# Layer 0 projections as three products of rounded halves, with the rotation tables loaded one stage earlier

### What does this kernel compute?

```python
def modulate(x, shift, scale):
    return x * (1 + scale) + shift
...
def window_gqa_mixer(h, hc, w_in, w_out, sink, rope, with_ctx_out):
    ...
    def project(t):
        n = t.shape[1]
        q, k, v = jnp.split(t @ w_in, [A_Q_COLS, A_Q_COLS + A_KV_COLS], axis=-1)
        return (q.reshape(B, n, A_KV_HEADS, A_GROUP, A_HEAD_DIM),
                k.reshape(B, n, A_KV_HEADS, A_HEAD_DIM),
                v.reshape(B, n, A_KV_HEADS, A_HEAD_DIM))

    q, k, v = project(h)
    qc, kc, vc = project(hc)
    q = apply_axial_rope(q, rope)
    k = apply_axial_rope(k, rope)
```

### What was edited?

The transposing stage writes its modulated tile to a float32 buffer `h`. ScalarE then rounds the whole tile to the type `float32r` (`hT_hi`), and VectorE subtracts the rounded tile from the exact one (`hT_lo`). The projection stage does the same to every weight tile. Each float32 product becomes three products of `float32r` parts that are summed in the same PSUM bank: high with high, high with low, low with high. The block that loads the rotation tables stands ahead of the transposing stage now.

```diff
@@ def stage_transposed(nc, dr, const, hT_hi, hT_lo, layer):
+        h = [st.sb(f"h{b}", [P, KD, P]) for b in range(2)]
...
                 def out(i, b, s):                                   # ScalarE
                     act.wait_ge(ps_full[b], i + 1)
+                    act.wait_ge(h_split[b], i + 1)
                     for k in range(0, KD // 2):
-                        last = nc.scalar.activation(hT[:, k, bass.ds((i * 2 + b) * P, P)], ps[b][:, k * P:(k + 1) * P],
+                        last = nc.scalar.activation(h[b][:, k, :], ps[b][:, k * P:(k + 1) * P],
                                                     ACT.Identity, bias=shift[:, s, k:k + 1], scale=scale1[:, s, k:k + 1])
                     last.then_inc(ps_free_a[b], 1)
+                    act.wait_ge(ps_free_a[b], i + 2)
+                    act.wait_ge(ps_free_v[b], i + 2)
+                    nc.scalar.activation(hT_hi[:, :, bass.ds((i * 2 + b) * P, P)], h[b][:, :, :], ACT.Copy).then_inc(h_rounded[b], 1)
...
                 def out(i, b, s):                                   # VectorE
                     dve.wait_ge(ps_full[b], i + 1)
+                    dve.wait_ge(h_split[b], i + 1)
                     for k in range(KD // 2, KD):
-                        last = nc.vector.tensor_scalar(hT[:, k, bass.ds((i * 2 + b) * P, P)], ps[b][:, k * P:(k + 1) * P],
+                        last = nc.vector.tensor_scalar(h[b][:, k, :], ps[b][:, k * P:(k + 1) * P],
                                                        scale1[:, s, k:k + 1], shift[:, s, k:k + 1], ALU.mult, ALU.add)
                     last.then_inc(ps_free_v[b], 1)
+                    dve.wait_ge(h_rounded[b], i + 1)
+                    tile = bass.ds((i * 2 + b) * P, P)
+                    nc.vector.tensor_tensor(hT_lo[:, :, tile], h[b][:, :, :], hT_hi[:, :, tile], ALU.subtract).then_inc(h_split[b], 1)
@@ def stage_window_qkv(nc, io, dr, const, hT_hi, hT_lo, v_all):      # SP
-                        sp.wait_ge(ps_full[2], 2 * i + b - 1)
+                        sp.wait_ge(w_split[b], i)
                         load(i, b)
                         store(i - 1, b)
@@ TensorE
-                        pe.wait_ge(w_in[b], 16 * i + 16)
+                        pe.wait_ge(w_split[b], i + 1)
                         for n, (at, size) in enumerate(N_CUTS):
                             pe.wait_ge(copied[n], 2 * i + b + 1)
                             for k in range(KD):
-                                last = nc.tensor.matmul(ps[n][:, 0:size], w[b][:, k, :], hT[:, k, at:at + size],
-                                                        start=(k == 0), stop=(k == KD - 1))
+                                nc.tensor.matmul(ps[n][:, 0:size], w_hi[b][:, k, :], hT_hi[:, k, at:at + size], start=(k == 0), stop=False)
+                                nc.tensor.matmul(ps[n][:, 0:size], w_hi[b][:, k, :], hT_lo[:, k, at:at + size], start=False, stop=False)
+                                last = nc.tensor.matmul(ps[n][:, 0:size], w_lo[b][:, k, :], hT_hi[:, k, at:at + size], start=False, stop=(k == KD - 1))
...
-                        last = nc.tensor.matmul(ps[t % 3][:, 0:A_KV * A_HD], hT[:, k, t * P:(t + 1) * P], wv[:, k, :],
-                                                start=(k == 0), stop=(k == KD - 1))
+                        nc.tensor.matmul(v_out, hT_hi[:, k, tokens], wv_hi[:, k, :], start=(k == 0), stop=False)
+                        nc.tensor.matmul(v_out, hT_hi[:, k, tokens], wv_lo[:, k, :], start=False, stop=False)
+                        last = nc.tensor.matmul(v_out, hT_lo[:, k, tokens], wv_hi[:, k, :], start=False, stop=(k == KD - 1))
@@ ScalarE: rounds the weights of both buffers first, then those of the next pair after each chunk's copies
+                def round_w(i, b):
+                    act.wait_ge(w_in[b], 16 * i + 16)
+                    nc.scalar.activation(w_hi[b][:, :, :], w[b][:, :, :], ACT.Copy).then_inc(w_rounded[b], 1)
@@ VectorE: the same order
+                def rest_w(i, b):
+                    dve.wait_ge(w_rounded[b], i + 1)
+                    nc.vector.tensor_tensor(w_lo[b][:, :, :], w[b][:, :, :], w_hi[b][:, :, :], ALU.subtract).then_inc(w_split[b], 1)
@@ program
-                hT = lq.sb("hT", [P, KD, TALL])
-                stage_transposed(nc, dr, const, hT, 0)
+                hT_hi, hT_lo = (lq.sb(n, [P, KD, TALL], F32R) for n in ("hT_hi", "hT_lo"))
                 tables = constants(lq, ["rot_a", "cos_a", "sin_a"])
-                stage_window_qkv(nc, io, dr, lambda n: tables[n][:, :], hT, v_all)
+                stage_transposed(nc, dr, const, hT_hi, hT_lo, 0)
+                stage_window_qkv(nc, io, dr, lambda n: tables[n][:, :], hT_hi, hT_lo, v_all)
```

More of the change, by code:

```diff
@@ L329, in _, with stage_transposed @@
                         last.then_inc(used, 1)
-def stage_transposed(nc, dr, const, hT, layer):
+def stage_transposed(nc, dr, const, hT_hi, hT_lo, layer):
     with Stage(nc, f"tr{layer}") as st:
         x = [st.sb(f"x{b}", [P, D]) for b in range(2)]
+        h = [st.sb(f"h{b}", [P, KD, P]) for b in range(2)]
         shift = st.sb("shift", [P, 2, KD])
@@ L341, in stage_transposed @@
         x_in, ps_full, ps_free_a, ps_free_v = (st.sems(n, 2) for n in ("x_in", "ps_full", "ps_free_a", "ps_free_v"))
+        h_rounded, h_split = st.sems("h_rounded", 2), st.sems("h_split", 2)
         m_in, m_ready = st.sem("m_in"), st.sem("m_ready")
@@ L401, in _ @@
                     dve.sem_inc(ps_free_v[b], 1)
+                    dve.sem_inc(h_split[b], 1)
                 dve.wait_ge(m_in, 64)
@@ L407, in out, with stage_window_qkv @@
                     dve.wait_ge(ps_full[b], i + 1)
+                    dve.wait_ge(h_split[b], i + 1)
                     for k in range(KD // 2, KD):
-                        last = nc.vector.tensor_scalar(hT[:, k, bass.ds((i * 2 + b) * P, P)], ps[b][:, k * P:(k + 1) * P],
+                        last = nc.vector.tensor_scalar(h[b][:, k, :], ps[b][:, k * P:(k + 1) * P],
                                                        scale1[:, s, k:k + 1], shift[:, s, k:k + 1], ALU.mult, ALU.add)
                     last.then_inc(ps_free_v[b], 1)
+                    dve.wait_ge(h_rounded[b], i + 1)
+                    tile = bass.ds((i * 2 + b) * P, P)
+                    nc.vector.tensor_tensor(hT_lo[:, :, tile], h[b][:, :, :], hT_hi[:, :, tile], ALU.subtract).then_inc(h_split[b], 1)
                 halves(dve, out)
 N_CUTS = [(0, BANK), (BANK, BANK), (2 * BANK, CTX)]
-def stage_window_qkv(nc, io, dr, const, hT, v_all):
+def stage_window_qkv(nc, io, dr, const, hT_hi, hT_lo, v_all):
     with Stage(nc, "qkv") as st:
         w = [st.sb(f"w{b}", [P, KD, P]) for b in range(2)]
+        w_hi, w_lo = ([st.sb(f"{n}{b}", [P, KD, P], F32R) for b in range(2)] for n in ("w_hi", "w_lo"))
         wv = st.sb("wv", [P, KD, A_KV * A_HD])
+        wv_hi, wv_lo = (st.sb(n, [P, KD, A_KV * A_HD], F32R) for n in ("wv_hi", "wv_lo"))
         raw = [st.sb(f"raw{b}", [P, SEQ]) for b in range(2)]
@@ L431, in stage_window_qkv @@
         w_in, cos_ready, out_ready, stored = (st.sems(n, 2) for n in ("w_in", "cos_ready", "out_ready", "stored"))
+        w_rounded, w_split = st.sems("w_rounded", 2), st.sems("w_split", 2)
+        wv_rounded, wv_split = st.sem("wv_rounded"), st.sem("wv_split")
         ps_full, copied = (st.sems(n, 3) for n in ("ps_full", "copied"))
@@ L483, in _ @@
                                              start=True, stop=True).then_inc(rot_full[n], 1)
-                pe.wait_ge(wv_in, 16)
+                pe.wait_ge(wv_split, 1)
                 for t in range(NT_ALL):
@@ L490, in _ @@
                     for k in range(KD):
-                        last = nc.tensor.matmul(ps[t % 3][:, 0:A_KV * A_HD], hT[:, k, t * P:(t + 1) * P], wv[:, k, :],
-                                                start=(k == 0), stop=(k == KD - 1))
+                        v_out, tokens = ps[t % 3][:, 0:A_KV * A_HD], slice(t * P, (t + 1) * P)
+                        nc.tensor.matmul(v_out, hT_hi[:, k, tokens], wv_hi[:, k, :], start=(k == 0), stop=False)
+                        nc.tensor.matmul(v_out, hT_hi[:, k, tokens], wv_lo[:, k, :], start=False, stop=False)
+                        last = nc.tensor.matmul(v_out, hT_lo[:, k, tokens], wv_hi[:, k, :], start=False, stop=(k == KD - 1))
                     last.then_inc(v_full, 1)
@@ L498, in _, with copies @@
                     act.sem_inc(copied[n], 1)
-                with act.Fori(0, PAIRS) as i:
-                    for b in range(2):
[L501 to L508, removed]
+                def round_w(i, b):
+                    act.wait_ge(w_in[b], 16 * i + 16)
+                    nc.scalar.activation(w_hi[b][:, :, :], w[b][:, :, :], ACT.Copy).then_inc(w_rounded[b], 1)
+                def copies(i, b):
+                    act.wait_ge(cos_ready[b], i + 1)
+                    for n in range(2):
+                        act.wait_ge(rot_full[n], 2 * i + b + 1)
```

(41 more changed lines are left out.)

### What did one profiled run look like?

How to read it: one execution, slowest core, us unless ns; L and a number is a source line. 1 busy time by engine, 2 the same in 40 slices (tenths; PEclk the granted TensorE clock), 3 DMA queues, 4 the chain that set the end, 5 groups by cost and what they waited for, 6 DMA issues and landing times. The chain is left out here.

```text
span 3963.8 us, 37650 instructions
## 1 busy us (share of the span) xinstructions
PE 3206.6 (81%) x13602; PEld 1519.8 (38%) x13602; DVE 1275.4 (32%) x1889; ACT 763.0 (19%) x1332; POOL 495.5 (12%) x390
## 2 busy tenths in 40 slices
PE   4499799979828999995197888888887839999990
PEld 0155566654423333331153444444443423333330
DVE  0211244433350000003622666666663340000006
ACT  0100222221101111111122333333331101111112
POOL 0011000001210000001300222222221200000004
PEclk8699899989859999997598999999998959999995
DMA  9621232233219999983500000000003239999955
GB/s 387 242 69 55 54 105 93 83 137 137 85 57 382 372 390 386 360 336 135 189 32 18 8 11 11 11 11 10 8 6 140 95 152 391 381 382 395 368 201 190
DMA packets 180553, 681.39 MB, mean 172 GB/s; under 512 B 40944, under 2 KB 67824, under 8 KB 157648
## 3 DMA queue, kind: packets, MB, share of 16 engines
q1 hardware_dynamic: 149696, 607.60, 39.7%
q0 software_dynamic: 13104, 37.76, 2.7%
q10 hardware_dynamic: 17584, 33.77, 2.4%
HBM read 588.00 MB, written 106.27 MB: 175 GB/s over the span
## 5 line engine op out<-in xcount | busy, mean ns | idle before, releaser
L2034 PE MATMUL moe_ps_g<-moe_wgu,moe_xT 128*64 128x512 f32 x3456 | 792.5, 601 | 10.6 <-DMA moe_wgu<-in_moe_w_up 8.3
L2034 PEld LDWEIGHTS moe_ps_g<-moe_wgu,moe_xT 128*64 128x64 f32 x3456 | 241.0, 138 | 466.0 <-issue 462.9
L2057 PE MATMUL moe_ps_y<-moe_wd,moe_aT 128*64 128x512 f32 x1728 | 391.8, 595 | 1.0 <-DVE moe_aT L2168 1.0
L2168 DVE COPY moe_aT<-moe_ps_a 128x256 f32<-128x256 f32 x108 | 45.8, 424 | 755.3 <-PE moe_ps_a L2044 755.3
L1373 ACT ACTIVATE mla_probs<-mla_ps_b 128x512 f32<-128x512 f32 x320 | 189.7, 595 | 414.3 <-PE mla_ps_b L1271 405.1
L1430 DVE TENSOR_REDUCE mla_top<-mla_ps_a 128x1 f32<-128x1280 f32 x128 | 190.2, 1486 | 87.6 <-PE mla_ps_a L1247 87.5
L1189 POOL TENSOR_TENSOR mla_acc<-mla_acc,mla_probs 128x512 f32<-128x512 f32 x128 | 164.0, 1281 | 431.1 <-ACT mla_probs L1373 431.1
L1247 PE MATMUL mla_ps_a<-mla_k_hi,mla_q_hi 96*128 96x512 f32 (+1 forms) x384 | 113.6, 408 | 124.1 <-DVE mla_q_raw L1412 65.1
L2057 PEld LDWEIGHTS moe_ps_y<-moe_wd,moe_aT 128*64 128x64 f32 x1728 | 119.4, 137 | 224.1 <-issue 216.4
L1278 PE MATMUL mla_ps_o<-mla_probs,mla_v_all 128*64 128x512 f32 x640 | 191.3, 680 | 1.0 <-DVE mla_outs L1452 1.0
L1998 POOL DMA_INDIRECT moe_rows<-scratch_h,ff_tokens x55 | 54.7, 994 | 1082.7 <-PE moe_ps_x L2021 1058.1
(11 more groups left out here) (260 smaller groups left out, 3826.1 us busy)
## 6 DMA issues: line engine op xcount, KB each, us to landing
moe_wgu<-in_moe_w_gate SPq DMA_DIRECT2D x64, 2048.0 KB, 13.1
moe_wgu<-in_moe_w_up SPq DMA_DIRECT2D x64, 2048.0 KB, 18.0
moe_wd<-in_moe_w_down SPq DMA_DIRECT2D x64, 2048.0 KB, 13.5
mods_w<-in_ada_w SPq DMA_DIRECT2D x24, 2048.0 KB, 28.1
scratch_y<-moe_y ACTq DMA_DIRECT2D x216, 128.0 KB, 7.6
scratch_y<-wat_zeros SPq DMA_DIRECT2D x14, 1024.0 KB, 4.5
scratch_y<-wat_zeros SPq DMA_DIRECT2D x26, 512.0 KB, 2.7
out_x<-scratch_x SPq DMA_DIRECT2D x18, 512.0 KB, 4.6
```

The source lines that it names most:

```text
L2034: last = nc.tensor.matmul(ps_g[n % 2][s * UNIT:(s + 1) * UNIT, :], xT[m % 2][:, k, at:at + UNIT], wgu[b][:, :, k, s * HALF:(s + 1) * HALF] ...
L2057: last = nc.tensor.matmul(ps_y[s * UNIT:(s + 1) * UNIT, (n % 2) * BANK:(n % 2 + 1) * BANK], aT[n % 2][:, j, s_a * UNIT:(s_a + 1) * UNIT], ...
```

### How fast was the old version?

| what | value |
|---|---|
| time, median of 3 runs (lowest to highest) | 3960.32 us (3951.66 to 3962.36) |
| the profiled execution: its own time, its span | 3965.64 us, 3963.8 us |
| its mean granted TensorE clock | 0.9 of full speed |
| transposing stage, first to last modulated tile | 161.9 to 188.7 us, ten tiles |
| from there to the first projection product | 188.7 to 201.3 us; the tables' transfers are issued at 190.4 to 191.7 us |
| one chunk of the projections, at the granted clock 1.00 | 18.9 us (rotation products begin at 221.08 and 239.98 us) |
| one tile of values | 3.45 us |
| TensorE between 201.2 and 397.7 us | busy 196.43 of 196.50 us, granted clock 0.99 |
| ScalarE modulates its half of one tile | 1.50 us |
| ScalarE copies 512 and 1280 columns (mean) | 597 ns and 1251 ns |

### What was predicted before the run?

The prediction took TensorE to bound the projections: -38 us for products, +11 for the transposing chain, +2.5 for the first weight tile, about -24, taken as -22. It forecast 3938 us, 8 times in 10 between 3922 and 3962.

### Faster or slower?

The edit saved 0.6% of the run time.

| kernel | time, median (lowest to highest) | ratio to before, 95% interval |
|---|---|---|
| before, with the runs beside the changed kernel | 3956.51 us (3951.66 to 3962.36) | |
| changed | 3934.39 us (3930.24 to 3936.91) | 0.994 [0.9925, 0.9954] |

A forecast was written before the change was run, and what follows sets the result against it.

The forecast's parts named there:

- The products' saving: Projections: three float32r products cost 0.69 instead of 0.86 us (512 columns), 0.36 instead of 0.43 (256); TensorE saves 38 us.
- The feared counter-case: Projections: 0.19 us weight loads don't hide, 480 products of 256 columns cost 96 instead of 69 us; kernel 3974 us.
- The transposing stage: Scaling, rounding and subtracting follow in a chain two buffers don't overlap: 3.8 instead of 2.7 us a tile, +11 us.
- The first weight tile: Projection stage: the first weight tile is rounded and subtracted before the first product, +2.5 us; later splits a chunk ahead.
- The table load: Moves from after the transposing stage to before it: the same 6 us in a block of its own, 0.
- The clock: Pauses at half clock may cost a little more, so -22 us is taken instead of about -24.

### Why was the prediction right?

**The main cause.** The kernel is 22 us faster because TensorE bounds the projections and three float32r products take less time than one float32 product. At the full granted clock three products of 512 columns took 3 x 0.227 = 0.68 us where one of float32 took 0.86, and three of 256 columns 0.36 us where one took 0.43. The projections shrank from 226 to 186 us. With all of the change's rounding kept and float32 products put back, the kernel took 3973 us, 14 us more than the kernel before beside it; so the products are worth 39 us, and the rest of the change costs 14.

**The products' saving, forecast 38 us.** It was 40 us from first to last product. The paces had been read from products that another stage of the same kernel already made, with at most 97 rows of contraction instead of 128; that carried over (0.227 and 0.12 us against 0.23 and 0.12). The Trainium skill, page "FP8 and Floating Point Precision", section "TensorE Precision Notes", says that true float32 takes four passes through the array, and that the reduced form reads the four bytes and truncates them. The trace agrees with four passes against one in the ratio: 0.86 against 0.227 us is 3.8. No run here shows the truncation. Three reduced products for one full one are thus a small gain, a fifth at 512 columns, and not a large one.

**The feared counter-case, a weight load that doesn't hide behind 256 columns, so that each such product takes 0.20 us (3974 us).** It did not occur: loads are recorded with 0.19 us each, yet products of 256 columns, each with a load of its own, followed each other in 0.12 us. The record's duration is not the load's pace.

**The transposing stage, forecast +11 us.** It grew by 12.1 us, from 26.8 to 38.9, at 3.91 us a tile where 3.8 were forecast. The forecast sum was VectorE's scaling, ScalarE's rounding and VectorE's subtraction one after the other, and the trace shows these in turn (1.36, 1.06 and 1.23 us), with either engine waiting 1.4 to 1.5 us a tile for the other. That it is mostly the chain and not the added work was tested in two steps: scaling the next tile ahead with the two buffers left the stage at 38.6 us, as the freeing of a buffer closed a ring of the same length; the same order with four buffers took 28.6 us and the whole kernel 3921.6 us, where the changed kernel took 3934.1 beside it. So the chain is 10 of the 12 us. The prediction put the chain down to the two buffers; in the changed kernel as it stands VectorE's own order of work closes it, as its next scaling follows its subtraction without a wait, and the buffers are the second limit, behind that.

**The first weight tile, forecast +2.5 us.** From the issue of the first weight load to the first product 4.67 us passed before (196.60 to 201.27) and 6.87 after (208.71 to 215.58), +2.2 us, with a rounding of 1.06 us and a subtraction of 1.23 us on the way. The other splits are done a chunk ahead and never reach the path: with only two of the three products left TensorE was still busy in 106.5 of 106.5 us of the chunks, and the attention started 55.6 us earlier, the whole time of the products left out.

**The table load, forecast 0.** Put back behind the transposing stage, it left the time at 3932 us, and the way from the end of the modulation stage to the first product at 61.1 us against 60.5. In both places it stands in a block of its own that nothing overlaps.

**The clock, forecast as a small extra loss, -22 instead of -24 us.** There was none: TensorE ran its first products at granted clock 0.50, the 1.2 GHz level, for about 4 us after the pause both before (4.2 us) and after (4.0 us), and at 1.00 from there on.

The sum of the terms, -24 us, lies near the start of the attention, 25.6 us earlier in the trace, and between the differences of the medians, 22 us in one series and 27 us in another. That the first of these is to the microsecond the -22 of the prediction is luck: the 2 us set aside for the clock did not occur, and the single terms were off by 0.3 to 2 us.

### What carries over to other kernels?

Before float32 products are replaced by split ones, take the pace of the split kind from starts in a timeline, not from the durations of records, and price the splitting as a chain: what each engine adds may fit beside the transfers, and the stage still gets longer if a tile must pass VectorE, ScalarE and VectorE again, or wait for a buffer's release, in turn. A reordering only helps if the number of buffers lets the ring open; count the operations between two uses of the same buffer before and after. A stage in a block of its own is on the path whatever it does: here the transposing stage took back 12 of the 40 us that the projections gained.

### What did the runs show of the hardware?

Weight loads overlap more than their records suggest: a record lasts 0.19 us, and products of 256 columns, each with a load of its own and two of three with another tile than the one before, still started every 0.12 us. At full clock 512 columns took 0.227 us. The Trainium skill, page "TensorE: Matmul & The Clock Gate", section "Back-to-back issue gap", gives N/2.4 + 2.5 ns for a single product in isolation, which makes 216 ns for 512 columns and, as an estimate, 109 for 256, and 131 ns for a sustained stream at 512. This kernel's streams were 227 and 120 ns, slightly above the first rule and, at 512, far from the second; the measurement decides here. The section "LDWEIGHTS (loading the stationary operand)" of that page has a load take its columns divided by 1.2 in ns, as an estimate 107 ns for 128. That fits the pace of 120 ns with a load to each product; the runs bound the load by these 120 ns and don't show its own time.

The output projection of layer 0, which the change doesn't touch, took 243.0 and 248.5 us in two profiled executions of the same kernel; a single profile's span is thus a poor measure of a change of 20 us, and the start of the stage behind the changed one a better one (421.0 and 420.3 us in the same two).
